# An mLSTM and chunk-MLP trunk on eight cores: gate rows by transfers, suffix sums by doubling, the prompt's state from halves

### What does this kernel compute?

```python
def mlstm_chunk(carry, inp):
    C, n, m = carry
    q, k, v, ig, lf = inp
    b = jnp.cumsum(lf, axis=-1)
    log_d = jnp.where(causal, b[..., :, None] - b[..., None, :] + ig[..., None, :], -jnp.inf)
    log_inter = b + m[..., None]
    m_t = jnp.maximum(log_inter, jnp.max(log_d, axis=-1))
    s = jnp.einsum('bhtd,bhsd->bhts', q, k) * jnp.exp(log_d - m_t[..., None])
    w_inter = jnp.exp(log_inter - m_t)
    num = jnp.einsum('bhts,bhsv->bhtv', s, v) + w_inter[..., None] * jnp.einsum('bhvd,bhtd->bhtv', C, q)
    den = jnp.sum(s, axis=-1) + w_inter * jnp.einsum('bhd,bhtd->bht', n, q)
    h = num / jnp.maximum(jnp.abs(den), jnp.exp(-m_t))[..., None]
    ...
    C_new = decay[..., None, None] * C + jnp.einsum('bhs,bhsv,bhsd->bhvd', w_s, v, k)
```

### Which lines change?

The rows of the heads go to a buffer in device memory and come back broadcast to 128 partitions, both by transfers that ScalarE issues; their use on VectorE and ScalarE moves back into the loop over the seven chunks. The suffix sums over chunks are made by three doubling additions on VectorE (`tails`), and two matmuls with them. The state is made per head from halves of `kx` (`kx_hi`, `kx_lo`) and of the value weights (`hi`, `lo`), 24 matmuls with 256 columns, instead of per piece of 128 columns in float32.

```diff
-N_SPLIT = N_WK + 2 * NPRI
+N_SPLIT = N_WK + 2 * NPRI + KD
+HI_AT_V = 2 * NPRI - 1
...
-    return i < N_WK + NPRI or N_WK + M_PX <= i < N_WK + M_V
+    return i < N_WK + NPRI or N_WK + M_PX <= i < N_WK + M_AOUT
...
# TensorE
             pe.wait_ge(prior_masked, 1)
-            flat = sp[:, :, :].rearrange("p c h -> p (c h)")
-            pe.matmul(bank[6][:, 0:NPRI * H], after[:, :], flat, start=True, stop=False)
-            for j in range(1, NPRI):
-                pe.matmul(bank[6][:, 0:(NPRI - j) * H], ones[:, :], flat[:, j * H:NPRI * H], start=False,
-                          stop=(j == NPRI - 1))
-            for c in range(NPRI):
-                ins = pe.matmul(bank[6][0:H, 64:65], sp[:, c, :], ones[:, 0:1], start=(c == 0), stop=(c == NPRI - 1))
+            pe.matmul(bank[6][:, 0:NPRI * H], after[:, :], sp.rearrange("p c h -> p (c h)"), start=True, stop=False)
+            pe.wait_ge(tails_ok, 1)
+            pe.matmul(bank[6][:, 0:NPRI * H], ones[:, :], tails[:, 3, 1:NPRI + 1, :].rearrange("p c h -> p (c h)"),
+                      start=False, stop=True)
+            ins = pe.matmul(bank[6][0:H, 64:65], tails[:, 3, 0, :], ones[:, 0:1], start=True, stop=True)
...
-            pe.wait_ge(s_ok, 1)
-            pe.wait_ge(qo_ok, H + 4)
-            for h in range(H):
-                pe.matmul(bank[h][:, 0:3 * TOK], sel[:, h, :], rows4[:, :, :].rearrange("r q t -> r (q t)"),
-                          start=True, stop=True).then_inc(row_mm, 1)
...
             def values(i):
-                m, h, j = M_V + i, i // 2, i % 2
-                if i == 0:
-                    pe.wait_ge(kx_dve, 1)
-                if i == 1:
-                    pe.wait_ge(kx_act, 4)
-                if i >= 2:
+                m = M_V + i
+                if i < 2:
+                    pe.wait_ge(kx_act, 1 + 5 * i)
+                    pe.wait_ge(kx_dve, 1 + 5 * i)
+                else:
                     pe.wait_ge(v_ok, i - 1)
-                    pe.wait_ge(c_dve, i - 1)
-                dense(bank[7 - i % 2][:, 0:TOK], m, full)
-                if i == 0:
-                    pe.wait_ge(kx_act, 4)
-                    pe.wait_ge(kx_dve, 4)
-                for k in range(KD):
-                    ins = pe.matmul(bank[i % 2][:, 0:P], kx[:, k, h * DK:(h + 1) * DK], raw_piece(m)[:, k, :],
-                                    start=(k == 0), stop=(k == KD - 1))
-                ins.then_inc(used, 1)
+                dense(bank[7 - i % 2][:, 0:TOK], m, full).then_inc(used, 1)
+
+            def own_state(h):
+
+                if h >= 2:
+                    pe.wait_ge(c_dve, h - 1)
+                chunk = 2 * NPRI + 2 * h
+                at = chunk % SPLIT
+                pe.wait_ge(hi_ok, HI_AT_V + 2 * h + 2)
+                pe.wait_ge(lo_ok, HI_AT_V + 2 * h + 2)
+                for n, (x, w) in enumerate(((kx_hi, hi), (kx_hi, lo), (kx_lo, hi))):
+                    for k in range(KD):
+                        ins = pe.matmul(bank[h % 2][:, 0:DV], x[:, k, h * DK:(h + 1) * DK], w[:, at:at + 2, k, :],
+                                        start=(k == 0 and n == 0), stop=(k == KD - 1 and n == 2))
+                ins.then_inc(c_mm, 1)
...
             values(0)
+            values(1)
 
             pe.wait_ge(n_sum, NPRI)
+            pe.wait_ge(kx_act, KD)
+            pe.wait_ge(kx_dve, KD)
             for h in range(H):
                 ins = pe.matmul(bank[2][:, h * P:(h + 1) * P], key_sum[:, h * DK:(h + 1) * DK], ones[:, :], start=True,
                                 stop=True)
             ins.then_inc(n_mm, 1)
-            values(1)
+            own_state(0)
...
                 else:
+                    own_state(i // 2)
                     numerators(h)
...
# ScalarE
             act.activation(wsrow[:, :], wsrow[:, :], ACT.Exp).then_inc(rows_exp, 1)
+            act.wait_ge(rows_exp, 1)
+            act.dma_start(rows_d[:, :, :], rows4[:, :, :]).then_inc(rows_out, 16)
...
             ahead(N_WK + NPRI)
-            for h in range(H):
-                act.wait_ge(row_mm, h + 1)
-                act.activation(rows[:, h, :, :], bank[h][:, 0:3 * TOK].rearrange("p (q t) -> p q t", q=3), ACT.Copy)\
-                    .then_inc(row_act, 1)
+            act.wait_ge(rows_out, 16)
+            act.dma_start(rows[:, :, :, :], rows_d[:, :, :].unsqueeze(0).to_broadcast([P, H, 3, TOK])).then_inc(rows_loaded, 16)
             upper_keys(0)
...
             for n, d in enumerate(KX_ORDER):
-                if n % 2 == 1:
-                    act.wait_ge(*((used, M_V) if n == KD - 1 else (kx_mm, n + 1)))
-                    act.activation(kx[:, d, :], bank[d][:, :], ACT.Copy, scale=gain[:, G_MIX + d:G_MIX + d + 1])\
-                        .then_inc(kx_act, 1)
+                act.wait_ge(*((used, M_V) if n == KD - 1 else (kx_mm, n + 1)))
+                act.activation(kx_hi[:, d, :], bank[d][:, :], ACT.Copy, scale=gain[:, G_MIX + d:G_MIX + d + 1])\
+                    .then_inc(kx_act, 1)
...
             for i in range(KD):
                 value(i)
+                if i % 2 == 0:
+                    ahead(N_WK + 2 * NPRI + i + 3)
...
# VectorE
             dve.tensor_tensor(sp[:, :, :], sp[:, :, :], valid, ALU.mult).then_inc(prior_masked, 1)
+            dve.wait_ge(prior_masked, 1)
+
+            for n in range(3):
+                step = 2 ** n
+                ins = dve.tensor_tensor(tails[:, n + 1, 0:NPRI, :], tails[:, n, 0:NPRI, :], tails[:, n, step:step + NPRI, :],
+                                        ALU.add)
+                if n < 2:
+                    link(ins)
+            ins.then_inc(tails_ok, 1)
...
-            dve.wait_ge(row_act, H)
-            dve.tensor_tensor(pm[:, :, :], over(negm[:, :], H), rows[:, :, M_ROW, 0:OWN], ALU.subtract).then_inc(d_arg, 1)
...
+                if c == 2:
+                    dve.wait_ge(rows_loaded, 16)
+                    dve.tensor_tensor(pm[:, :, :], over(negm[:, :], H), rows[:, :, M_ROW, 0:OWN], ALU.subtract).then_inc(d_arg, 1)
...
+                    dve.tensor_tensor(qw[:, :, :], qT[:, :, :], rows[:, :, W_ROW, :], ALU.mult).then_inc(qw_ok, 1)
+                if c == 4:
                     dve.wait_ge(d_exp, 1)
...
+            dve.wait_ge(n_sum, NPRI)
             for n, d in enumerate(KX_ORDER):
-                if n % 2 == 0:
-                    dve.wait_ge(kx_mm, n + 1)
-                    dve.tensor_scalar(kx[:, d, :], bank[d][:, :], gain[:, G_MIX + d:G_MIX + d + 1], None, ALU.mult)\
-                        .then_inc(kx_dve, 1)
+                dve.wait_ge(kx_act, n + 1)
+                dve.scalar_tensor_tensor(kx_lo[:, d, :], bank[d][:, :], gain[:, G_MIX + d:G_MIX + d + 1],
+                                         kx_hi[:, d, :].bitcast(F32), ALU.mult, ALU.subtract).then_inc(kx_dve, 1)
...
+            ahead(N_WK + 2 * NPRI + 3)
             for i in range(2, KD):
-                state_part(i)
+                if i % 2 == 0:
+                    ahead(N_WK + 2 * NPRI + i + 3)
+                else:
+                    state_part(i // 2)
```

More of the change, by code:

```diff
@@ L188, in build @@
         const = sb("const", [P, N_CONST])
-        rowc = sb("rowc", [P, N_ROWC])
+        rowc = sb("rowc", [H, R_SEL])
         after = sb("after", [P, P])
@@ L197, in build @@
         gain = const[:, C_GAIN:C_GAIN + N_GAIN]
+        n_own = sq[:, :, :].rearrange("p k t -> p (k t)")[:, QK_W:QK_W + H * P].rearrange("p (h t) -> p h t", h=H)
         key_sum = sq[:, :, :].rearrange("p k t -> p (k t)")[:, 0:QK_W]
-        sel = rowc[:, R_SEL:R_SEL + H * P].rearrange("r (h p) -> r h p", h=H)
         with ExitStack() as part:
@@ L223, in build @@
             with ExitStack() as sub:
-                kx = pa("kx", [P, KD, QK_W], sub)
+                kx_hi = pa("kx_hi", [P, KD, QK_W], sub, F32R)
                 vT = pa("vT", [P, KD, TOK], sub)
@@ L229, in build @@
             pa("hold_wk", [P, KD * QK_W + 4 * KD * TOK])
-            keys = pa("keys", [P, NPRI, 2, HALF])
+            with ExitStack() as sub:
+                keys = pa("keys", [P, NPRI, 2, HALF], sub)
+            with ExitStack() as sub:
+                kx_lo = pa("kx_lo", [P, KD, QK_W], sub, F32R)
+            pa("hold_keys", [P, KD * QK_W])
             with ExitStack() as sub:
@@ L249, in build @@
             fac = pa("fac", [P, H, TOK])
-            n_own = pa("n_own", [P, H, P])
             n_smp = pa("n_smp", [P, H, P])
             zp = pa("zp", [P, 2, NPRI, H])
-            sp = pa("sp", [P, NPRI, H])
+            tails = pa("tails", [P, 4, NPRI + 4, H])
+            sp = tails[:, 0, 0:NPRI, :]
             wgt = pa("wgt", [P, NPRI, H])
@@ L270, in build @@
             wsrow = pa("wsrow", [H, TOK])
-            rows4 = pa("rows4", [P, 3, TOK])
+            rows4 = pa("rows4", [H, 3, TOK])
             amax = pa("amax", [H, 1])
@@ L318, in build @@
             sem(x) for x in ("gate_mm", "gate_b", "gate_z", "gate_act", "own_mm", "own_b", "own_ok", "qo_ok"))
```

(72 more changed lines are left out.)

### Where does the old version spend its time?

The page is one execution under the profiler, slowest core; times in us unless marked ns, Lnnn a source line. Parts: engine busy times, 40 slices in busy tenths (PEclk is TensorE's granted clock), DMA queues, the critical chain, the costliest instruction groups (busy, mean ns, idle before and its releaser), DMA issues.

```text
span 567.8 us, 10188 instructions; the slowest of 8 cores (565.1 to 567.8 us)
## 1 busy us (share of the span) xinstructions
PE 557.5 (98%) x4391; PEld 544.7 (96%) x4391; DVE 176.2 (31%) x485; ACT 122.8 (22%) x272; POOL 4.5 (1%) x10
## 2 busy tenths in 40 slices
PE   7999999999999999999999999999999999999994
PEld 7999998889999999999999999999999999999994
DVE  3753136832226421211201123434314122121113
ACT  4666327412122120000000031321003000000001
POOL 0000000000000010000000000000000000000000
PEclk8999999999999999999999999999999999999998
DMA  8789566411231889998888788785598888888821
GB/s 217 253 287 306 175 199 205 158 42 61 87 113 38 283 246 315 289 301 280 285 264 272 268 254 253 254 249 188 188 302 257 283 266 273 266 266 274 269 91 43
DMA packets 36941, 126.61 MB, mean 223 GB/s; under 512 B 4348, under 2 KB 6524, under 8 KB 36864
## 3 DMA queue, kind: packets, MB, share of 16 engines
q1 hardware_dynamic: 36464, 125.63, 69.4%
q10 hardware_dynamic: 432, 0.33, 0.2%
HBM read 124.17 MB, written 1.77 MB: 222 GB/s over the span
## 4 chain that ended last, share of the span: by engine, by line
PE 96%; DMA 2%; DVE 1%; ACT 0%; SPq 0%; issue 0%; DVEq 0%
PE bank L479 47%; PE bank L512 24%; PE bank L696 7%; PE bank L549 6%; PE bank L718 3%; PE bank L489 2%; DMA raw<-w_keys 2%; PE bank L872 1%; PE bank L589 1%; PE bank L578 1%; PE bank L768 1%; PE bank L671 1%; PE bank L758 0%; PE bank L746 0%; PE bank L556 0%; PE bank L873 0%
## 5 line engine op out<-in xcount | busy, mean ns | idle before, releaser
L479 PE MATMUL bank<-full,raw 128*128 128x144 f32 x2144 | 268.2, 286 | 0.0
L479 PEld LDWEIGHTS bank<-full,raw 128*128 128x128 f32 x2144 | 264.4, 190 | 0.6 <-issue 0.3
L512 PE MATMUL bank<-hid,raw 128*128 128x144 f32 x704 | 86.6, 286 | 0.0
L512 PEld LDWEIGHTS bank<-hid,raw 128*128 128x128 f32 x704 | 86.4, 190 | 0.0
L1453 DVE TENSOR_TENSOR summed<-bank,rinv 128x144 f32<-128x144 f32 x44 | 13.5, 307 | 131.2 <-PE bank L479 131.1
L1098 ACT ACTIVATE sg<-summed 128x144 f32<-128x144 f32 x44 | 14.2, 323 | 148.8 <-DVE summed L1454 148.8
L1430 DVE TENSOR_TENSOR xT<-xT,bank 128x144 f32<-128x144 f32 x32 | 9.7, 304 | 104.8 <-PE bank L512 104.8
L1086 ACT ACTIVATE sq<-xT 128x144 f32<-128x144 f32 x32 | 10.3, 323 | 125.4 <-DVE xT L1430 125.4
L512 PE MATMUL bank<-gated,raw 128*128 128x144 f32 x256 | 31.6, 286 | 0.0
L512 PEld LDWEIGHTS bank<-gated,raw 128*128 128x128 f32 x256 | 31.4, 190 | 0.0
L1474 DVE TENSOR_TENSOR summed<-bank,rinv 128x144 f32<-128x144 f32 x32 | 9.6, 302 | 41.3 <-PE bank L479 41.0
(11 more groups left out here) (246 smaller groups left out, 509.3 us busy)
## 6 DMA issues: line engine op xcount, KB each, us to landing
raw<-units SPq DMA_DIRECT2D x208, 512.0 KB, 4.9
xp<-prior_x SPq DMA_DIRECT2D x7, 512.0 KB, 6.0
raw<-prior_x SPq DMA_DIRECT2D x7, 512.0 KB, 4.8
raw<-prior_t SPq DMA_DIRECT2D x6, 512.0 KB, 8.4
raw<-w_keys SPq DMA_DIRECT2D x3, 520.0 KB, 8.8
xT<-own SPq DMA_DIRECT2D x4, 144.0 KB, 8.4
raw<-w_keys SPq DMA_DIRECT2D x2, 260.0 KB, 5.5
c_smp<-state_in SPq DMA_DIRECT2D x1, 514.0 KB, 5.5
```

Of the source, the lines that this page charges most:

```text
L479: ins = pe.matmul(out, raw_piece(m)[:, k, :], x[:, k, :], start=(k == 0), stop=(k == KD - 1))
L512: ins = pe.matmul(bank[b][:, 0:TOK], raw_piece(m)[:, t % KD, :], x[:, k, :], start=(k == 0), stop=(k == nk - 1))
```

### How long did it take before?

| what | before |
|---|---|
| time, median of 3 runs | 569.82 us (569.03 to 571.58) |
| the profiled execution | 569.58 us, span of its slowest core 567.8 us |
| busy: TensorE, VectorE, ScalarE | 98%, 31%, 22% of the span |
| mean granted TensorE clock of that core | 0.994 |
| chain of waits, by engine | TensorE 96%, DMA 2%, VectorE 1% |
| 512 KB loads, from issue to landing, median | 4.8 to 8.4 us by source |

### What was expected?

TensorE was taken to bound the kernel (96% of the chain of waits): 569.8 - 7.3 us removed + 1.2 us given back = 563.7 us. Predicted 563.6 us, 8 times in 10 between 561.6 and 566.4.

### What happened to the run time?

Run time went down by 0.96%.

| what | before | after |
|---|---|---|
| time, median of 4 runs | 569.68 us (569.03 to 571.58) | 564.17 us (563.79 to 565.49) |
| ratio after / before | | 0.9904, 95% interval 0.9884 to 0.9925 |
| the profiled execution, span of its slowest core | 569.58, 567.8 us | 564.23, 562.4 us |
| busy: TensorE, VectorE, ScalarE | 557.5, 176.2, 122.8 us | 552.1, 187.4, 132.1 us |
| mean granted TensorE clock of that core | 0.994 | 0.994 |

What follows compares the result with a forecast made beforehand.

Steps and rivals of the forecast that it cites:

- The work taken off TensorE: In the changed stage, about 71 to 178 us: rows, suffix sums and own state together take 7.3 us less on TensorE.
- The rows' 3.1 us: The row broadcast by matmul at 85.27 us, 3.10 us on TensorE, goes entirely, replaced by transfers that ScalarE issues.
- the suffix sums' 1.5 us: Of suffix-sum pieces of 1.32 and 0.42 us on TensorE, two matmuls of about 0.2 us remain: 1.5 us less.
- the state's 2.7 us: The own state's 14.2 us on TensorE becomes 96 matmuls of 0.12 us each, 11.5 us: 2.7 us less.
- The new wait: At the output gate, TensorE arrives 4.6 us earlier, VectorE's `cols` only 1.5 us earlier: about 0.9 us of wait.
- Waits at the seams of the state: Extra value splits and low halves of the keys' product fit idle ScalarE and VectorE time, with perhaps 0.3 us of waits.
- what is saved stays saved: The later stages run without a gap behind full buffers, so the saving reaches the kernel's total time.
- The ways to a slower kernel: Two ways to miss the forecast time: about 573 us, or a milder 566 us; chance of a slower kernel 0.02.
- The feared waits for the splits of the value pieces: Strongest adverse case: splits not hidden, TensorE waits 1.23 us for each of eight, 9.8 us, about 573 us; no own chance.
- held by the write of the rows: Milder adverse case: ScalarE is held 8.4 us before the first key halves, costing some 2 us, 566 us; no own chance.

### Why was the prediction right in its size, and which terms it missed?

**Main cause.** The kernel is bound by TensorE, and three pieces of work were taken off it: 2.90 us for spreading the heads' rows (3.10 us of matmuls, less 0.20 us, because the gate behind them took 1.96 us and takes 2.16 us now that it follows four small transposes), 1.40 us of small suffix matmuls, and 2.96 us of the state's matmuls. That is 7.3 us, of which 1.0 us turned into a new wait and 0.7 us into slower matmuls elsewhere, which leaves 5.5 us: 569.7 to 564.2 us. Put back one at a time, the row matmuls cost 1.9 us on the chain of waits (the kernel took 566.7 us), the suffix matmuls 1.4 us (565.3 us), the float32 state with the old buffer addresses 2.2 us (566.4 us): together 5.5 us. By the medians they cost 2.9, 1.5 and 2.5 us, 6.9 us together; the medians also depend on when the slowest core comes to the stage (0.7 us later in the first one's profile than in that of the kernel after), so the chain is the closer measure.

**The work taken off TensorE (7.3 us forecast) was sized right.** The rows' 3.1 us came out as 2.9, the suffix sums' 1.5 us as 1.4, the state's 2.7 us as 2.96. The state was sized from other matmuls of the same kind in the profile before, 0.12 us for one of 260 columns; its 96 matmuls took 11.3 us (four times 2.82 to 2.85 us) instead of 14.2 us.

**The new wait (0.9 us forecast) was right in place and size.** VectorE's copy of `cols`, small columns of the gates, stands behind a split into halves and a key weighting. It came only 1.3 us earlier than before (at 87.5 instead of 88.8 us), about the suffix sums' share, and the last output gate now waits for it: TensorE idled 0.8 us, and the gate behind the idle time took 0.3 us longer. With the copies moved into VectorE's idle time, and no matmul changed, the stretch fell by 1.02 us.

**Waits at the seams of the state (0.3 us forecast) were mis-sized: there were none.** The forecast allowed 0.3 us for TensorE waiting on the halves of the value weights and of `kx`. With the state in float32 again VectorE's busy time was 11 us lower and ScalarE's 10 us lower, so the halves cost these engines that much, but TensorE waited for none of it: the last stretch, from the end of the product to the output projection, fell by 2.96 us, where the state's own matmuls fell by 2.9 us.

**The step that failed** is the assumption, not spelled out, that the matmuls which the diff leaves alone would keep their time: the forecast had it that what is saved stays saved. The product of weighted keys and earlier tokens went from 38.47 to 39.20 us on every core, 4 ns for each of its 168 matmuls of 512 columns. The sum held no such term; this missing 0.7 us, less the superfluous 0.3 us, is most of the 0.6 us by which the forecast was too low (563.6 against 564.2 us). The cause is where `kw_hi` and `kw_lo` lie, the halves of the weighted keys that the product streams: a larger buffer below them moved their start from 32 bytes past a multiple of 64 to a multiple of 64. In six kernels the product took 38.45 to 38.47 us with the first (before, the state put back, the padding added) and 39.19 to 39.21 us with the second (after, the rows put back, the suffix sums put back), whether or not the 864 KB transfer of rows was there. The padding of 224 bytes changed nothing but addresses; the copies of `cols` moved in the same kernel, but the kernel with the float32 state had them at their later place and took 38.46 us. So it is shown that the address decides. Not tried is which part of it does: these buffers alone, what lies above them and moved along, or their place against that of the stationary halves, which lie 32 bytes past a multiple of 64 in all six. Nor does any run tell 64 bytes from a larger power of two, because the padding put the buffers exactly 2048 bytes above their place in the kernel before.

**The ways to a slower kernel did not come.** The feared waits for the splits of the value pieces (9.8 us) would stand in the last stretch, which fell by 2.96 us. ScalarE was not held by the write of the rows: in the kernel after it issued the write at 79.5 us and the load at 83.8 us, and made the first key halves at 84.9 us. The load took 9.7 us to land, and its first reader ran at 108.2 us.

### What carries over to other kernels?

Where one engine fills the chain of waits, price a change by that engine's rows, and then look for the chain on another engine that now has to arrive earlier: here a copy of 0.15 us queued behind 2.6 us of less urgent work on another engine cost 1.0 us, and moving it forward in its own engine's order won that back. Compare after a change also the pieces that it does not touch; a buffer that grew shifted its neighbours and slowed 168 matmuls by 2%. With both mended, the same kernel took 561.7 us.

### What did the runs show of the hardware?

- A matmul of 512 float32r columns is issued every 229 or every 233 ns (38.47 against 39.20 us for 168), according to where the buffers lie: 224 bytes of padding below the streamed buffers brought 39.20 us back to 38.45 us. The Trainium skill's page "SBUF — State Buffer" (Specifications (TRN2)) names cachelines of 16 bytes and a penalty for crossing to a new line; both starts, 0 and 32 past a multiple of 64, are multiples of 16, so that by this alone the two would cost the same, and the measured times differ by 0.73 us.
- The 864 KB of rows, the last of which arrive while the product runs, cost the product nothing: the DMA engines were busy for 98% of the time between 89.98 and 96 us, and the product took 39.20 us with the transfer and 39.21 us without it. The Trainium skill's page "SBUF — State Buffer" (SBUF: two separate sides) says that engine ports and DMA ports are separate and that a transfer and a compute operation can't slow each other; these 39.20 and 39.21 us agree.
- Here halves are cheaper than float32 even with three matmuls for one: 24 float32r matmuls of 256 columns took 2.85 us where the 16 float32 matmuls of 128 columns that they replace took 3.56 us, twice 1.78 us.
